# Two transformer blocks on one core: plain fp32 products in place of sums of high and low parts

## The edit

Every matrix product with a weight is now one plain fp32 matmul on the item as it landed, with fp32 activations; the splits of weights, activations and expert gates are gone, and with them their buffers. The ring holds eight items. All 256 tokens go through the dense expert layer (32 steps of gates in place of 24), and the path of gathered rows is gone, with its joining at the end. VectorE and ScalarE now wait for items that TensorE has used (`ahead`), which paces their side work. The loops that were written with registers are unrolled.

```diff
-RAW = 4
+RING = 8
...
-SD = S - SG
...
-    STEPS = SD // TG
-    CTS = [W(QTR * SD * q, QTR, SD) for q in range(2)]
+    CTS = [W(QTR * S * q, QTR, S) for q in range(2)]
...
         def gemm(g, side=None, turned=None, turning=None):
...
-                            pe.matmul(o, hi, wh, start=(j + k == 0), stop=False)
-                            pe.matmul(o, hi, wl, start=False, stop=False)
-                            mm = pe.matmul(o, lo, wh, start=False, stop=(j == 3 and k == 3))
+                            mm = pe.matmul(ps[:, 2 * par + t, 0:width], g.rows[:, c, t * P:(t + 1) * P], w,
+                                           start=(j + k == 0), stop=(j == 3 and k == 3))
...
-        def activations(i, s, q):
...
-            for k0 in range(0, KC, 2):
-                for k in (k0, k0 + 1):
-                    pe.matmul(both_parts, hi_e[:, e % 3, k * P:(k + 1) * P], hT[:, k, :, 0:SD], start=(k == 0),
-                              stop=False, skip_group_check=True)
-                for k in (k0, k0 + 1):
-                    mm = pe.matmul(ps[:, s % 2, 0:SD], lo_e[:, e % 5, k * P:(k + 1) * P], hT_hi[:, k, 0:SD],
-                                   start=False, stop=(k == KC - 1), skip_group_check=True)
+        def activations(m, q):
+
+            n, a = u_first[q] + m, QTR * q + m
+            arrived(n)
+            if a >= 2:
+                pe.wait_ge(gelu_done, a - 1)
+            for k in range(KC):
+                mm = pe.matmul(ps[:, a % 2, 0:S], raw[:, n % RING, k * P:(k + 1) * P], hT[:, k], start=(k == 0),
+                               stop=(k == KC - 1))
...
-        def outputs(i, s, q, first, last):
+        def outputs(m, q):
...
-                if b < 4:
-                    ch, cl = C[s][:, 0:P], C[s][:, S:S + P]
-                    pe.matmul(o, ch, wh, start=begins, stop=False, skip_group_check=True)
-                    pe.matmul(o, ch, wl, start=False, stop=False, skip_group_check=True)
-                    mm = pe.matmul(o, cl, wh, start=False, stop=ends_, skip_group_check=True)
-                else:
-                    c2 = C[s][:, P:S]
-                    pe.matmul(o, c2, wh, start=begins, stop=False, skip_group_check=True)
-                    mm = pe.matmul(o, c2, wl, start=False, stop=ends_, skip_group_check=True)
+                mm = pe.matmul(ps[:, b, :], CTS[q % 2][:, m, b // 4 * P:(b // 4 + 1) * P],
+                               raw[:, n % RING, b % 4 * 512:(b % 4 + 1) * 512], start=first and b in fresh, stop=ends_,
+                               skip_group_check=True)
...
-        def split(q, s, size):
-
-            dve.wait_ge(hi_done, 4 * q + (s + 1))
...
-            dve.tensor_tensor(w_lo[:, s, 0:size], raw[:, s, 0:size], w_hi[:, s, 0:size].bitcast(F32),
-                              ALU.subtract).then_inc(lo_done, 1)
...
+        def ahead(n):
+
+            if n >= 2:
+                dve.wait_ge(item_used, n - 1)
...
-            pe.matmul(ps[:, 4 + n, :], PAIRS[:, 0], x[:, 1, n * 512:(n + 1) * 512], start=True, stop=False)
-            pe.matmul(ps[:, 4 + n, :].rearrange("p (a t) -> p a t", t=SG), PAIRS[:, 1], YSUM[:, 8 * n:8 * n + 8],
-                      start=False, stop=True).then_inc(joined, 1)
```

More of the change, by code:

```diff
@@ L155, in W @@
         return v
-    landed = [sem(f"landed{s}") for s in range(RAW)]
-    hi_done = sem("hi_done")
-    lo_done = sem("lo_done")
+    landed = [sem(f"landed{s}") for s in range(RING)]
     item_used = sem("item_used")
@@ L233, in build_in @@
     dve_out = sem("dve_out")
-    mix_hi = sem("mix_hi")
+    mix_act = sem("mix_act")
     mix_ready = sem("mix_ready")
-    mix_lo = sem("mix_lo")
+    mix_dve = sem("mix_dve")
+    windowed = sem("windowed")
+    scored = sem("scored")
+    raised = sem("raised")
+    keyed = sem("keyed")
     gelu_done = sem("gelu_done")
-    sums_done = sem("sums_done")
     cmp_ready = sem("cmp_ready")
@@ L270, in __init__ @@
             self.step, self.order = step, order
-            self.hi, self.lo, self.norm = rows[:, :, 0], rows[:, :, 1], norm
+            self.rows, self.norm = rows, norm
             self.first = len(items) // 4
@@ L387, in build_in, with __init__ @@
     END_BANKS = (4, 5, 6, 7, 0, 1, 2, 3)
-    c_first = [QTR * q for q in range(PARTS)]
     turn_counts = [(0, 0)]
     class Turn:
-        def __init__(self, blocks, split=False, dve_only=False):
-            self.first, self.blocks, self.split = len(turn_counts) - 1, blocks, split
+        def __init__(self, blocks, rows=False, dve_only=False):
+            self.first, self.blocks, self.rows = len(turn_counts) - 1, blocks, rows
             for b, (_, outs) in enumerate(blocks):
@@ L402, in __init__ @@
                 n = len(outs)
-                if split:
-                    turn_counts.append((a + n, d + n))
-                elif (self.first + b) % 2 == 0 and not dve_only:
+                if (self.first + b) % 2 == 0 and not dve_only:
                     turn_counts.append((a + n, d))
@@ L423, in row_turn @@
             blocks.append(([src[:, t, (k + i - shift) * P:(k + i - shift + 1) * P] for i in range(2) for t in range(NT)],
-                           [(dst[:, k + i, 0], dst[:, k + i, 1], (i * S, (i + 1) * S),
+                           [(dst[:, k + i], (i * S, (i + 1) * S),
                              gains[:, gain, k + i:k + i + 1] if gain is not None else None) for i in range(2)]))
-        return Turn(blocks, split=True)
+        return Turn(blocks, rows=True)
     units = []
@@ L587, in build_in @@
     TP = TG // 2
[L588 to L594, removed]
+    hot_r = WB(18432, 2, TP, P, 2).rearrange("p (b u r j) -> p b u r j", b=2, u=TP, j=2)
+    hot_e = WB(19456, 2, TP, E1, 2).rearrange("p (b u e j) -> p b u e j", b=2, u=TP, j=2)
+    hot_g = WB(20480, 2, TP, 3, E1, 2).rearrange("p (b u n e j) -> p b u n e j", b=2, u=TP, n=3, j=2)
+    GATES = WB(23552, S // 2, 3, 2).rearrange("p (u n j) -> p u n j", n=3, j=2)
+    E1B, E2B = [WB(23936 + 128 * k, S // 2, 2).rearrange("p (u j) -> p u j", j=2) for k in range(2)]
+    IOTA_B = WB(24192, P, 2).rearrange("p (r j) -> p r j", j=2)
+    REST = W(24320, 2, S)
     KEPT = PARTS - 1
     PIECES = 8
-    STAGE = W(18528, 2, KEPT * QTR * TG)
-    GBUF = W(12288, STEPS, QTR, TG)
+    STAGE = W(24832, 2, KEPT * QTR * TG)
+    GBUF = W(16384, STEPS, QTR, TG)
     gates_kept = nc.dram_tensor("gates_kept", (P, KEPT, STEPS, QTR * TG), F32, kind="Internal").ap()
[L601 to L606, removed]
     PQT = W(0, KC, S)
@@ L659, in _ @@
                     sp.dma_start(Y[:, t, D // 2:D], A["mem"][t * P:(t + 1) * P, D // 2:D]).then_inc(mem_in, 16)
[L660 to L664, removed]
+            if n >= RING:
+                sp.wait_ge(item_used, n - RING + 1)
+            dst = raw[:, n % RING, 0:it.size]
+            sp.dma_start(dst, it.src).then_inc(landed[n % RING], 16)
+            if n == 3:
                 for t in range(NT):
@@ L671, in _ @@
             for m in range(QTR):
[L672 to L676, removed]
+                e = n_static + QTR * n + m
+                sp.wait_ge(item_used, e - RING + 1)
+                sp.dma_start(raw[:, e % RING], of[q * QTR + m]).then_inc(landed[e % RING], 16)
+        for i, t in enumerate((1, 0)):
+            sp.wait_ge(dve_out, i + 1)
             sp.dma_start(out[0, t * P:(t + 1) * P, 1024:2048], x[:, t, 1024:2048]).then_inc(out_done, 16)
@@ L805, in turn_pair, with arrived @@
             turns[name][1] += 1
-        def gemm(g, side=None, turned=None, turning=None):
-            n_full = sum(w == g.step for w in g.widths)
-            def group(i, q, width, turned=None, turning=None, order=(0, 1, 2, 3)):
-                par = (g.first + q) % 2
-                for j in range(4):
[L814 to L818, removed]
-                    else:
-                        pe.wait_ge(lo_done, 4 * i + (4 * g.first + j + 1))
-                    n = 4 * g.first + j
+        def arrived(n):
+            pe.wait_ge(landed[n % RING], 16 * (n // RING) + 16)
@@ new lines, in rows_turned @@
+        def rows_turned(T, blocks):
+            a, d = turn_counts[T.first + blocks]
+            pe.wait_ge(turn_act, a)
+            pe.wait_ge(turn_dve, d)
+        def gemm(g, side=None, turned=None, turning=None):
+            for i, width in enumerate(g.widths):
+                if g.dve0 + i - 1 > 0:
+                    if not g.adds:
+                        pe.wait_ge(evac_act, g.act0 + i - 1)
+                    pe.wait_ge(evac_dve, g.dve0 + i - 1)
+                par = (g.first + i) % 2
+                for j in range(4):
+                    n = 4 * (g.first + i) + j
+                    if turned and i == 0:
+                        rows_turned(plan[turned], 2 * j + 2)
+                    arrived(n)
@@ L834, in group @@
                     mm.then_inc(item_used, 1)
[L835 removed]
+                    if turned and i == 0 and (j == 0 or turned == "mem0" and j == 1):
                         turn_pair(turned)
[L837 removed]
```

(234 more changed lines are left out.)

604 lines of the change are left out of this document (99 added, 505 removed).

## The computation

```python
z = h @ w_in[i]
x = x + jnp.concatenate([pool_out, attn_out], axis=-1) @ w_out[i]
...
u = jnp.take(w_u, ib, axis=0)              # 128 experts of each token
a = jnp.einsum('td,tkd->tk', hb, u)
c = gb * jax.nn.gelu(a)
vv = jnp.take(w_v, ib, axis=0)
y = jnp.einsum('tk,tkd->td', c, vv)
```

## Baseline

| what | before |
|---|---|
| median of three timed runs | 2785.73 us (2784.95 to 2785.98) |
| span of the profiled execution | 2785.3 us |
| TensorE (PE) busy | 2719.7 us, 98%, 15058 matmul instructions |
| VectorE (DVE) busy | 2115.7 us, 76% |
| ScalarE (ACT) busy | 1318.9 us, 47% |
| GpSimd (POOL) busy | 218.8 us, 8% |
| moved by DMA | 693.09 MB, mean 249 GB/s |
| TensorE's share of the chain of waits | 65%, VectorE 12% |
| granted TensorE clock | 0.99 to 1.00 of full speed in all stretches but the last, 0.92 |

### Its profile

One profiled execution on the slowest core, in us unless ns is written; L12 is line 12 of the kernel. 1 busy time (PEld: TensorE's weight loads), 2 busy tenths in 40 slices (PEclk: granted clock), 3 DMA queues, 4 the chain that ended last, 5 costly groups with the idle time before them and its releaser, 6 DMA issues.

```text
span 2785.3 us, 36660 instructions
## 1 busy us (share of the span) xinstructions
PE 2719.7 (98%) x15058; PEld 2387.1 (86%) x15058; DVE 2115.7 (76%) x2745; ACT 1318.9 (47%) x1495; POOL 218.8 (8%) x141
## 2 busy tenths in 40 slices
PE   8999999999999999999999999999999999999998
PEld 7888888789888888888889999998799879998886
DVE  5656777665668754555567899978989898999898
ACT  5544464554344543344653444554444444444444
POOL 0000000000000000000000000001211111113352
PEclk9999999999999999999999999999999999999999
DMA  7555554254545355544545666679999999999996
GB/s 266 182 206 174 186 189 162 86 184 166 181 157 188 128 185 181 186 151 182 177 144 184 231 214 233 242 255 385 400 374 383 386 402 374 382 368 398 401 398 281
DMA packets 113110, 693.09 MB, mean 249 GB/s; under 512 B 12904, under 2 KB 25952, under 8 KB 34416
## 3 DMA queue, kind: packets, MB, share of 16 engines
q1 hardware_dynamic: 73152, 522.03, 50.9%
q0 software_dynamic: 18832, 136.88, 12.3%
q10 hardware_dynamic: 20960, 31.84, 3.1%
HBM read 676.45 MB, written 13.63 MB: 248 GB/s over the span
## 4 chain that ended last, share of the span: by engine, by line
PE 65%; DVE 12%; ACT 3%; DMA 2%; issue 1%; ACTq 0%; DVEq 0%
PE ps L1344 7%; PE ps L831 6%; PE ps L833 6%; PE ps L832 6%; DVE lo_e L2293 6%; PE ps L1347 4%; PE ps L1384 4%; PE ps L1385 3%; PE ps L1386 3%; PE ps L1390 3%; PE ps L1389 3%; PE ps L891 3%; PE ps L893 3%; PE ps L892 3%; ACT hi_e L1483 2%; PE ps L919 1%
## 5 line engine op out<-in xcount | busy, mean ns | idle before, releaser
L2296 DVE TENSOR_TENSOR w_lo<-raw,w_hi 128x2048 fp32r<-128x2048 f32 (+3 forms) x243 | 539.3, 2228 | 287.2 <-ACT w_hi L1486 280.8
L1483 ACT ACTIVATE hi_e<-raw_e 128x2048 fp32r<-128x2048 f32 x256 | 489.4, 1913 | 325.7 <-DMA raw_e<-in_w_v 188.3
L2293 DVE TENSOR_TENSOR lo_e<-raw_e,hi_e 128x2048 fp32r<-128x2048 f32 x256 | 586.8, 2292 | 62.0 <-ACT hi_e L1483 59.3
L1486 ACT ACTIVATE w_hi<-raw 128x2048 fp32r<-128x2048 f32 (+3 forms) x243 | 451.1, 1867 | 293.4 <-DMA raw<-in_w_in_2.0 79.1
L1344 PE MATMUL ps<-hT,hi_e 128*128 128x384 f32 x2048 | 552.9, 351 | 9.6 <-DVE lo_e L2293 6.4
L831 PE MATMUL ps<-w_hi,hT 128*128 128x512 f32 (+3 forms) x1280 | 495.1, 387 | 9.5 <-DVE w_lo L2296 6.2
L833 PE MATMUL ps<-w_hi,hT 128*128 128x512 f32 (+3 forms) x1280 | 487.6, 381 | 0.0
L832 PE MATMUL ps<-w_lo,hT 128*128 128x512 f32 (+3 forms) x1280 | 487.0, 380 | 0.0
L1347 PEld LDWEIGHTS ps<-hT,lo_e 128*128 128x128 f32 x2048 | 370.5, 188 | 0.0
L1347 PE MATMUL ps<-hT,lo_e 128*128 128x192 f32 x2048 | 370.2, 262 | 0.0
L1344 PEld LDWEIGHTS ps<-hT,hi_e 128*128 128x128 f32 x2048 | 310.1, 191 | 13.9 <-DVE lo_e L2293 9.7
(11 more groups left out here) (371 smaller groups left out, 4290.5 us busy)
## 6 DMA issues: line engine op xcount, KB each, us to landing
raw_e<-in_w_u_t SPq DMA_DIRECT2D x128, 1024.0 KB, 6.1
raw_e<-in_w_v SPq DMA_DIRECT2D x128, 1024.0 KB, 9.4
raw<-in_w_in_2.0 SPq DMA_DIRECT2D x32, 1024.0 KB, 4.8
raw<-in_odd_w.0 SPq DMA_DIRECT2D x20, 1024.0 KB, 4.8
raw<-in_even_w.3608 SPq DMA_DIRECT2D x16, 1024.0 KB, 4.8
raw<-in_w_out.0 SPq DMA_DIRECT2D x16, 1024.0 KB, 4.9
raw<-in_w_out.1 SPq DMA_DIRECT2D x16, 1024.0 KB, 4.9
raw<-in_w_out_2.0 SPq DMA_DIRECT2D x16, 1024.0 KB, 4.8
```

The source lines that it names most:

```text
L1483: act.activation(hi_e[:, e % 3], raw_e[:, e % 5], ACT.Copy).then_inc(hi_done, 1)
L1486: act.activation(w_hi[:, s, 0:size], raw[:, s, 0:size], ACT.Copy).then_inc(hi_done, 1)
L2293: dve.tensor_tensor(lo_e[:, e % 5], raw_e[:, e % 5], hi_e[:, e % 3].bitcast(F32), ALU.subtract).then_inc(lo_done, 1)
L2296: dve.tensor_tensor(w_lo[:, s, 0:size], raw[:, s, 0:size], w_hi[:, s, 0:size].bitcast(F32), ALU.subtract).then_inc(lo_done, 1)
```

## Forecast, written ahead of the run

TensorE was taken to bound the kernel: projections +331, U +292, V +298 and gates +11 us make +932 us, less some 30 us for waits and joining matmuls, giving 3690 us, 8 times in 10 between 3640 and 3740.

## On the chip

| | before | after |
|---|---|---|
| median of timed runs | 2785.86 us | 3660.07 us (3659.57 to 3660.55) |
| span of the profiled execution | 2785.3 us | 3658.7 us |
| TensorE busy | 98%, 15058 matmul instructions | 99%, 12642 |
| TensorE's share of the chain of waits | 65% | 98% |
| moved by DMA | mean 249 GB/s | mean 153 GB/s |

A forecast was written before the change was run, and what follows sets the result against it.

The forecast's parts named there:

- The mechanism: TensorE, busy for 2719.7 of 2785.3 us, bounds the kernel; what counts is its time for each 1 MB weight item.
- the deduction of 30 us: Taken off the +932 us: waits for low parts, most of TensorE's 65 us idle at best, and joining matmuls, 7 us.
- The price of a plain matmul: On TensorE, two records a matmul: 0.86 us for 512 columns, 0.43 us for 256, so about 6.87 us an item.
- one way to be faster: A plain matmul in a long stream costs one record, 3.43 us an item: about 2000 us; faster had chance 0.01.
- The projections, +331 us: Some 233 full weight items of the projections, each +1.42 us on TensorE, from 5.44 to about 6.87 us.
- The expert layer, +292 us for U, +298 for V, +11 for the gates: 128 U items at +2.28 us, 128 V items at +2.33 us, 192 small gate matmuls at about 0.06 us.
- The freed engines pay little: Splits on VectorE and ScalarE and indirect row reads go, but were hidden behind TensorE, so they pay little.

## Review

### Why the prediction was right

The prediction was 3690 us, between 3640 and 3740 us, and slower with a chance of 0.98. Measured were 3660.07 us, 31.4% more than before. The mechanism held; of the terms of the sum, the one that was mis-sized is the deduction of 30 us, which was 58 us.

**The main cause.** TensorE was busy for 98% of the time before and for 99% after, and a plain fp32 product costs it more than three float32r matmuls do: 0.858 us for 512 columns, in two records of 0.429 us, against 3 x 0.227 = 0.68 us. With three float32r matmuls a product put back into the changed kernel, and nothing else changed but the type its tiles are declared with and the queue that loads the weights, the kernel took 3015 us in place of 3660 us. So 645 of the 874 us come from the form of the product; 637 of them were found in the distances between the product matmuls themselves. With the expert layer cut back on top of that to the tokens of before (192 of 256, and two matmuls in place of three for the second block of the items that give outputs, V), it took 2836 us: another 179 us are the 64 tokens that are now computed densely. The split hangs on the order: taken away first, from plain products, the 64 tokens were 231 us. The remaining 50 us is a balance. In the items that give scores (U) the kernel before shared one matmul of 384 columns between two of the three products, which the run without that sharing paid for with 87 us; against it stand some 37 us that the change won.

**The price of a plain matmul, taken from the few that the kernel before had.** The prediction read it from matmuls that were fp32 already: sixteen records of 512 columns at its end and a group of eight with 256 columns gave 0.43 and 0.215 us a record. In the changed kernel they take 0.429 and 0.216 us in streams of thousands. This step carried the whole forecast, and it held within a per cent. The granted clock was 0.997 of full speed before and 0.998 after, the level of 2.4 GHz, at which 2 x 512 columns are 0.427 us: a record takes the time of two passes of its columns. Whether the engine makes two passes or takes the columns at half the rate, the traces do not tell. The Trainium skill, "TensorE: Matmul & The Clock Gate", section "Back-to-back issue gap", gives N / 2.4 + 2.5 ns for an isolated matmul of N columns. With 2N in place of N, a reading of mine that the page does not make, that is an estimate, from the page's formula, of 429.2 ns for 512, 215.8 for 256 and 162.5 for 192 columns; the traces have 429, 216 and 163 (192 columns in the run that kept plain products for 192 tokens). A float32r matmul of 512 columns took 227 ns where the formula gives 215.8. For a sustained stream of loads and matmuls the same section has about 131 ns at 512 columns, which no stream here came near; the measured distances decide.

**Two records, not one.** The forecast named one way to be faster, a plain matmul that costs only one of its records in a long stream, for 2000 us. The trace shows two records to every product, of 0.429 us each at 512 columns.

**The projections, +331 us.** The prediction took them as 233 full items of 1 MB, each 5.44 us before and 6.87 us after. They came to +302 us, by adding up the distances from each start to the next over both traces. The product was priced rightly but what stood there before was undersized: 233 items of 5.44 us are 1267 us, and TensorE had spent 1309 us on them. What the distances have beyond the median of their line and shape adds up to 35 us there before and 11 us after, so most of the difference is delays that are gone after. A price from an undisturbed item was taken for the price of all.

**The expert layer, +292 us for U, +298 for V, +11 for the gates.** They were +285, +285 and +11 us. U and V before were undersized in the same way: they took 600 us where the prices of undisturbed items give 589 us, and 594 where they give 580 us.

**What comes off, 30 us.** For the waits that fall away and the matmuls that joined the gathered rows at the end I took 30 us off as one sum, and read the waits from TensorE's idle time. This is the term that was too small. By the distances over both traces, the products with weights and the gates came to +882 us in place of +932 us, and all other matmuls fell by 10 us, 6 of them the joining. The real deduction was 932 - 874 = 58 us. TensorE's idle time alone, 65.6 us before and 32.1 us after, does not show it: a matmul's record of 0.39 us reaches some 0.16 us beyond the 0.227 us by which it delays the next, and so covers part of each wait.

**The freed engines pay little.** VectorE went from 2116 to 625 us busy and ScalarE from 1319 to 349 us, and the time rose. The waits by which they are now paced by item cost nothing that can be measured: without them the kernel took 3659.69 us.

### What to carry to other kernels

A change that frees three engines and adds work to the one that is busy for 98% is priced on that one alone. Price a form of instruction from the distance between starts in a trace where it already runs, and count all its records; then take the old cost from the whole trace, not from one undisturbed item, because what falls away includes the old waits. Where a matmul is short, fewer columns stop paying: with 192 columns in place of 256, a quarter less, a float32r matmul took 0.112 us in place of 0.120 us. One matmul of 384 columns that serves two products, as the kernel before had it, avoids that.

### What the runs showed of the hardware

A plain fp32 matmul cost 3.78 float32r matmuls of the same 512 columns, 0.858 against 0.227 us. Its two records take little more than four times what the columns need at 2.4 GHz (0.853 us), while a float32r matmul takes 13 to 14 ns more than its columns: 0.227 for 0.213 us at 512 columns, 0.167 for 0.153 at 368, 0.120 for 0.107 at 256.

A matmul with a fresh fp32 weight block of 128 columns did not go under about 0.11 us in a stream of its like. With three float32r matmuls a product and 192 tokens, those of 192 columns took 0.112 us where the columns take 0.080. In the changed kernel 32 records of plain matmuls with 15 columns also lie 0.112 us apart, by the median:

```profile
603.19 3.73 PE L1035 MATMUL ps<-work 128*128 128x15 f32 x32
```

In the kernel before, where two matmuls of 192 columns alternate with two of 384, each with its own block, those of 192 came 0.099 us apart by the median, so this holds for streams of one short form alone.

What sets the 0.112 us is not shown. The loads of weights are a candidate: blocks of bf16, whose load records are 0.097 us long and not 0.19 us as with fp32, came 0.057 us apart. That TensorE loads weights (PEld) in all of 100 us of such a stretch does not settle it. The first row is of U items with 192 columns, the second of projections with three float32r matmuls a product and 256 columns, where a matmul takes 0.120 us, 13 ns more than its columns, so that its pace goes by the columns; the columns of the rows are the stretch, its length, then the busy time of each engine:

```profile
core 0: us, PE busy (x) PEld busy (x) DVE busy (x) ACT busy (x) POOL busy (x), PEclk, DMA share, GB/s
2060.00:2160.00 100.00, 100.00 (x898) 100.00 (x897) 6.81 (x19) 6.29 (x19) 10.08 (x19) 1.00 0.59 194
1600.00:1700.00 100.00, 100.00 (x836) 100.00 (x836) 9.74 (x18) 10.93 (x24) 9.02 (x17) 1.00 0.52 183
```

The loads are busy throughout in both, since a load's record is longer than either distance, and no run made the loads shorter.
